# Second merge of an encoder block: GpSimd prepares the next stage between a chunk's gate weights and its branch weights

### Which function is being tuned?

```python
x = x + 0.5 * swiglu(rmsnorm(x, ffn1_norm[l]), ffn1_w_gate[l], ffn1_w_up[l], ffn1_w_down[l])
h = rmsnorm(x, mix_norm[l])
proj = h @ w_in[l]
y_na = neighbourhood_attention(na_q, na_k, na_v, na_rpb[l]) @ w_br_na[l]
...
o_diff = differential_attention(dq[0], dq[1], dk[0], dk[1], dv, lam, slopes)
o_diff = rmsnorm(o_diff, diff_subln[l]) * (1.0 - lam_init)
y_diff = o_diff @ w_br_diff[l]
...
y_mem = memory_attention(mq, mk, mv) @ w_br_mem[l]
g = jax.nn.sigmoid((h @ w_gate[l] + b_gate[l]).astype(jnp.float32)).astype(h.dtype)
merged = g[:, :, 0] * y_na + g[:, :, 1] * y_diff + g[:, :, 2] * y_mem
x = x + merged @ w_out[l]
x = x + 0.5 * swiglu(rmsnorm(x, ffn2_norm[l]), ffn2_w_gate[l], ffn2_w_up[l], ffn2_w_down[l])
```

### What was edited?

`pool_merge` takes a function that it calls between a chunk's gate load and its branch load; merge 1 passes `pool_df_beside`, which was called after both before. `load_df_w` can load some of the three tiles of a head: the first head's three are spread over chunks 2, 3 and 4, the second head's over chunk 6 (one) and chunk 7 (two). Memsets and small loads come one chunk earlier. The instructions are the same, and no wait is added or removed.

```diff
-        def pool_merge(e, b, c):
-
+        def pool_merge(e, b, c, beside=None):
             sl = c % 2
...
             e.dma_start(out=wgts[b][sl], in_=kpn(wgate_d[:, g0:g0 + 128])).then_inc(sm[f"wg{sl}"], 16)
+            if beside:
+                beside(e, c)
             if c >= 2:
                 e.wait_ge(sm["g_yp"], 32 * b + 4 * (c - 1))
...
-        def load_df_w(e, h):
+        def load_df_w(e, h, kinds=(0, 1, 2)):
             li = 8 + h
             if h >= 2:
                 e.wait_ge(sm["d_job"], JOB["q", 4 * h - 6] + 1)
-            for i, c0 in enumerate((O_DQ, O_DK, O_DV)):
+            for i in kinds:
+                c0 = (O_DQ, O_DK, O_DV)[i]
...
         def pool_df_beside(e, c):
 
+            if 2 <= c <= 4:
+                load_df_w(e, 0, [c - 2])
             if c == 2:
-                load_df_w(e, 0)
-            if c == 3:
                 zero_df_q(e)
                 zero_df_k(e, 0)
-            if c == 4:
+            if c == 3:
                 zero_df_k(e, 1)
                 zero_df_k(e, 2)
-            if c == 5:
+            if c == 4:
                 zero_df_k(e, 3)
                 load_df_qaug(e, 0)
-            if c == 6:
+            if c == 5:
                 load_df_qaug(e, 1)
                 load_df_aug(e, 0)
                 e.dma_start(out=corr, in_=corr_d).then_inc(sm["d_con"], 16)
+            if c == 6:
+                load_df_w(e, 1, [0])
             if c == 7:
+                load_df_w(e, 1, [1, 2])
                 load_df_aug(e, 1)
-                load_df_w(e, 1)
...
             for c in range(KD):
-                pool_merge(e, 1, c)
-                pool_df_beside(e, c)
+                pool_merge(e, 1, c, pool_df_beside)
```

### What does the profiler show before the change?

How to read it: one execution, slowest core, us unless ns; L and a number is a source line. 1 busy time by engine, 2 the same in 40 slices (tenths; PEclk the granted TensorE clock), 3 DMA queues, 4 the chain that set the end, 5 groups by cost and what they waited for, 6 DMA issues and landing times.

```text
span 1836.0 us, 29130 instructions; the slowest of 8 cores (1823.3 to 1836.0 us)
## 1 busy us (share of the span) xinstructions
PE 1786.4 (97%) x11814; PEld 927.7 (51%) x11814; DVE 794.1 (43%) x1323; ACT 717.2 (39%) x1000; POOL 137.2 (7%) x164
## 2 busy tenths in 40 slices
PE   7999999999999999998999999999999999999998
PEld 4444444444554455543577777654454444444443
DVE  3243332422733256654544555445552333424228
ACT  5610111021843266642388778862461101110115
POOL 1010000000010110024000000002100100000000
PEclk9999999999999999999999999999999999999999
DMA  9570414413052444044210101006620703133004
GB/s 164 152 92 1 57 24 46 58 23 34 13 53 24 46 36 53 2 41 47 23 19 2 19 3 19 1 7 87 75 33 14 92 1 49 33 47 58 1 1 184
DMA packets 128864, 79.53 MB, mean 43 GB/s; under 512 B 68896, under 2 KB 116416, under 8 KB 128736
## 3 DMA queue, kind: packets, MB, share of 16 engines
q0 software_dynamic: 123184, 59.03, 27.8%
q1 hardware_dynamic: 5552, 18.64, 3.0%
HBM read 128.28 MB, written 8.39 MB: 74 GB/s over the span
## 4 chain that ended last, share of the span: by engine, by line
PE 90%; ACT 4%; DMA 2%; DVE 2%; issue 1%; POOL 0%; SPq 0%; DVEq 0%; ACTq 0%; POOLq 0%
PE P L495 16%; PE B L441 16%; PE P L774 8%; PE P L457 8%; PE B L457 8%; PE B L1201 5%; PE B L785 4%; PE P L1185 4%; PE B L923 3%; PE P L1428 2%; ACT R L1282 2%; PE B L919 2%; PE B L1136 2%; PE B L1145 2%; PE B L659 2%; PE B L956 1%
## 5 line engine op out<-in xcount | busy, mean ns | idle before, releaser
L508 ACT ACTIVATE R<-B 128x512 f32<-128x512 f32 x176 | 105.1, 597 | 698.9 <-PE B L441 698.8
L441 PE MATMUL B<-hT,R 128*128 128x512 bf16 x1408 | 332.3, 379 | 2.6 <-DMA R<-ffn_w_gate 1.7
L495 PE MATMUL P<-R 128*128 128x512 bf16 x1408 | 313.2, 379 | 1.7 <-DVE xs L548 0.9
L1282 ACT ACTIVATE R<-P 128x1024 bf16<-128x1024 f32 x256 | 253.7, 1024 | 70.6 <-PE P L1185 38.0
L548 DVE SCALAR_TENSOR_TENSOR xs<-P,xs 128x512 f32<-128x512 f32 x256 | 176.7, 691 | 111.0 <-PE P L495 110.3
L441 PEld LDWEIGHTS B<-hT,R 128*128 128x128 bf16 x1408 | 137.1, 98 | 167.9 <-issue 4.6
L495 PEld LDWEIGHTS P<-R 128*128 128x128 bf16 x1408 | 132.1, 97 | 176.4 <-issue 30.1
L774 PE MATMUL P<-hT,R 128*128 128x512 bf16 x768 | 182.8, 383 | 5.4 <-DMA R<-w_gate 5.4
L532 DVE TENSOR_TENSOR R<-B,R 128x512 bf16<-128x512 f32 x88 | 60.8, 691 | 245.3 <-PE B L457 238.0
L457 PE MATMUL P<-hT,R 128*128 128x512 bf16 x704 | 166.3, 379 | 0.0
L457 PE MATMUL B<-hT,R 128*128 128x512 bf16 x704 | 166.3, 379 | 0.0
(11 more groups left out here) (165 smaller groups left out, 1696.8 us busy)
## 6 DMA issues: line engine op xcount, KB each, us to landing
R<-ffn_w_gate POOLq DMA_DIRECT2D x22, 512.0 KB, 9.2
R<-ffn_w_up POOLq DMA_DIRECT2D x22, 512.0 KB, 11.5
R<-ffn_w_down POOLq DMA_DIRECT2D x6, 1536.0 KB, 19.2
y<-R SPq DMA_DIRECT2D x15, 512.0 KB, 2.6
R<-w_in POOLq DMA_DIRECT2D x28, 256.0 KB, 8.0
xs<-x SPq DMA_DIRECT2D x12, 512.0 KB, 6.9
R<-w_gate POOLq DMA_DIRECT2D x24, 256.0 KB, 5.5
R<-nab POOLq DMA_DIRECT2D x4, 768.0 KB, 8.9
```

What stands on the lines that cost most here:

```text
L441: ins = e.matmul(bk(u % 2), lhsT=wgs[s][sl][:, k, cc * 128:(cc + 1) * 128], rhs=hT[:, k, n * 512:(n + 1) * 512], start=(k == 0), stop=(k = ...
L495: ins = e.matmul(bk(4 + d % 2), lhsT=actT[:, c, t * 128:(t + 1) * 128], rhs=wds[gi % 2][:, c, j * 512:(j + 1) * 512], start=(c == 0), stop ...
L508: e.activation(out=sgs[u % 2], in_=bk(u % 2), func=AF.Silu)._wait_ge(sm[f"f{s}_gate"], u + 1).then_inc(sm[f"f{s}_silu"], 1)
L1282: e.activation(out=dE[U % 3], in_=pairs[U % 2][:, :], func=AF.Exp, bias=-SLOPES[blk // 4] * 512.0 * abs(kt // 4 - blk % 4))._wait_ge(sm["d ...
```

### How fast was the old version?

| | us |
|---|---|
| median of 3 runs | 1833.73 |
| lowest and highest of them | 1832.02, 1835.46 |
| the profiled execution | 1837.61 |
| its longest span (core 3) | 1836.0 |
| busy in it: TensorE | 1786.4 |
| VectorE | 794.1 |
| ScalarE | 717.2 |
| GpSimd | 137.2 |

### What did the forecast say?

TensorE, busy 97% of the span, bounds the kernel, and the slowest core sets the time. Core 3's -7.3 us gives 1828.7 + 1.6 = 1830.3, full carry-over 1826.4; forecast 1829.0 us, range 1825.8 to 1833.0.

### Did it help?

The kernel needs nearly the same time, 0.21% less.

The changed kernel takes 1830.88 us in the median, the kernel before 1835.14 beside it (22 executions of each). In some executions of either kernel the cores of one die, or of both, show a clearly lower granted clock and the time is up to 18% longer; medians here are of all executions unless said otherwise, while ratios compare the others, called undisturbed. The ratio is 0.9979, 95% interval 0.9972 to 0.9985: 0.21% faster. The interval lies on both sides of the 0.2% that the prediction took as the least that can be told from no change, so by that bound "faster" is not clear of "same". The undisturbed executions of the changed kernel run from 1830.02 to 1831.81.

The account below looks back on a forecast made before the run.

Parts of the forecast that it names:

- The place and the cause: Second merge, core 3: TensorE waits 5.4 us for chunk 3's gate weights, queued behind three w_in loads.
- 3.9 us a load: Core 3's DMA queue: 4.5 loads of 256 KB from 814.97 to 832.50 us, taken as 3.9 us each.
- rival (3): Second merge, chunk 7: wait moves to branch weights behind a gate load and two w_in loads; 1836.3 us, chance 0.04.
- The sum for core 3: Second merge: wait for chunk 3's gate weights and the clock's fall go, -7.3 us; all other terms nothing.
- The times on GpSimd: Second merge, core 3: GpSimd free at about 812.7, chunk 3's gate load issued at 816.7, landing 5.8 us later.
- Chunk 7: Second merge, tightest chunk: branch weights behind a gate load and two w_in loads still land with 6 us in hand.
- The memsets beside VectorE: Second merge: GpSimd's memsets now run beside other VectorE work and cost nothing.
- From core 3 to the time: Whole kernel: 1830.3 us for the profiled execution, 1826.4 with full carry-over to ordinary runs; 1829.0 taken, -4.7 against the median.
- rival (1): Slowest core of ordinary runs started late and hardly stalled: stall gone, little gained, say 1831.3 us; chance 0.30.
- The 0.60 for a time below 1830.1: Whole kernel: chance 0.60 of "faster", meaning below 1830.1 us, as about 0.2% (3.7 us) can be told from no change.
- Rival (2): Second merge: neighbours' traffic, not the queue, sets the gate load's landing, so the stall stays; 1833.7 us, chance 0.08.
- What would show it: Second merge signs: no w_gate wait, landing within 8.5 us, L647 to L1136 under 378 us, clock 1.00, ends within 6 us.

Follow-up runs that it names:

- the 75 executions: The kernel before, unchanged: its undisturbed executions whose cores are known; the slowest core's median is 1832.6 us.
- the spread alone: Changed kernel with the preparations called behind both loads of a chunk, w_in loads still one a chunk: 1830.57 us, ratio 0.9995 to the changed kernel.

### Why was the prediction right, and where it was off?

**The place and the cause**: right. The stall came from three w_in loads ahead of chunk 3's gate load. With the queue empty and the load issued 0.84 us later still, the stall is gone; with six ahead it grows to 7.4 to 11.1 us. The 3.9 us a load were too many as a price for one more load: from landing to landing it is 2.8 us on the same core. The sum did not rest on it, only the room at chunk 7 and the prices of rival (3).

**The sum for core 3**, -7.3 us: the stretch from L647 to the next stage became 7.2 us shorter. The two stretches are not equal otherwise: the clock fell at the merge's start in both, and the first gate units took 8.50 us after and 8.26 before. That fall is also what the prediction left unexplained of core 3: its stretch was 9.5 us longer than core 0's (384.7 against 375.2), and the stall is 7.3 of them. With the stall gone it is still 2.3 us longer, 377.5, on a core whose clock falls there.

**The times on GpSimd.** I had it free at 812.7 and the gate load issued at 816.7 on the old core 3's time. With branch units 1.82 us earlier here (824.51 against 826.33), the rows give 809.15 + 1.80 + 1.82 = 812.8 and 814.86 + 1.82 = 816.7. The landing was to be 5.8 us and was 5.9; the bound of 8.5 was not needed.

**Chunk 7**: 6 us in hand, measured 6.3. **The memsets beside VectorE**: 3.55 and 1.80 us, as before, and TensorE's rhythm is 2.59 us. That a memset is as long as before says nothing of VectorE, so here is its second TENSOR_TENSOR, with both inputs in SBUF, from 804 to 813 us on core 0, before without and after with the 128x4096 memset beside it (807.06 to 810.60):

```profile
L814 DVE TENSOR_TENSOR R<-R 128x512 bf16<-128x512 f32 x3 | 2.1, 691 | 0.1
...
L815 DVE TENSOR_TENSOR R<-R 128x512 bf16<-128x512 f32 x3 | 2.1, 692 | 0.1
```

Nothing is lost there either.

**From core 3 to the time**: this step was mis-sized. The sum on the profiled execution's own ground gave 1830.3, and the profiled execution of the changed kernel took 1830.77. I then went down to 1829.0, since the ordinary runs before lay 3.9 us below the profiled one and might have carried the full 7.3. They don't: in the 75 executions the slowest core has a median of 1832.6, in the changed kernel 1828.75. So the gain is 4.3 us by the medians, 3.9 by the ratio, in place of 4.7, and it came near the forecast's size although the time did not go where I put it: 1830.88 is 1.9 us over the forecast and inside the range. (The kernel before took 1835.14 in this comparison, 1.4 us more than the 1833.73 that I subtracted from.)

What sets the time now is seen in the traces. In the three profiled executions of the changed kernel L647 starts between 501.3 and 506.1 us, the stretch behind it takes 375.2 to 377.5 and the rest 946.8 to 947.2. The slowest cores, with 1829.2, 1828.7 and 1828.8 us, had started L647 at 505.6, 504.0 and 505.3. A late start and the clock's fall remain, and the change touches neither. That is the floor that rival (1) speaks of, and 1830.88 lies nearer to its 1831.3 than to my 1829.0. Its other half, that the slowest core of an ordinary run had hardly a stall, is not what the traces before show: the slowest one waited 5.4 us in one execution and 2.7 in the other. So forecast and rival each had a part of it right. The 0.60 for a time below 1830.1 isn't borne out either: the time is 0.8 us over that line, and the ratio's interval lies across it.

**Rival (2)**, that neighbours' traffic and not the queue sets the landing: refuted. But the same queue did not stall core 0, so the stall took the queue and slow loads together: from the first w_in landing to the gate load's, it was 2.8 us a load on core 3 and (826.0 - 821.0) / 3 = 1.7 on core 0. What makes loads slower on one core, the neighbours' traffic or something else, wasn't tried and stays open. **Rival (3)**: its mechanism was shown with six w_in loads ahead, and is absent with two.

**What would show it.** No wait for w_gate, issue 10.7 us ahead, the stretch from L647 under 378 us on all cores (377.5 at most), ends within 3 us: as stated. One sign was off. The clock is not 1.00 at the merge's start, which the trace before would have told, as the first 32 gate matmuls of core 3 took 8.26 us there as well.

### What carries over to other kernels?

Ask of a late load first what stands ahead of it in the queue, and then when it was issued. Move what is needed later behind it, or into earlier time in which the issuing engine only waits; either was enough here, the spread alone with next to no margin. To price one more load ahead, take the time from landing to landing, and not the whole time over the number of loads. A kernel of many cores is as slow as its unluckiest one: only 22% of the cores were over 1830.4, but 63 of 75 executions had one. Taking the stall away brings the time down to the floor of the other cores, not by the size of the largest stall. So read the spans of all cores, and where each was ahead of the stage in question; what the next slowest core has is as far as the time can fall.

### What was not expected of the hardware?

The same 256 KB loads, back to back from GpSimd, landed 2.8 us apart on core 3 and 1.7 on core 0 in the first trace, and 2.6 us apart on core 0 with six in the queue. Core 3 was the slowest in one execution (1836.0 us) and the fastest in another (1824.0).

The clock fell after some waits and not after others, and not in order of their length. With six loads at chunk 7, core 2 waited 2.94 us and its next 16 branch matmuls took 5.30 us; core 3 waited 2.04 and they took 3.61, as without a wait (3.62 in the changed kernel):

```profile
878.93 3.61 PE L786 MATMUL B<-R 128*128 128x512 bf16 x16 [2.04 <-DMA R<-w_br_na]
```

And ahead of the merge, where no wait is over 1.00 us and short matmuls stand between them, it fell on some cores and not on others, at the same place of the same program.
